# Reordered TensorE work in the four mixer turns of a hybrid encoder step: first memory keys in a bank of their own, value products moved

## The diff under test

Three places move in a mixer turn. The first half of the memory keys (`U_MK0`) is made in bank 7 and no longer in bank 0, so it waits for the last square roots that read bank 7 and not for the copies in bank 0, and ScalarE copies it before the exponentials of tile 0. The values of tile 2 are multiplied right after the transposes of VR, ahead of GR's projection. The second memory values are made ahead of the values of tile 3. The number of matmuls, copies and transfers stays as it was.

```diff
-            def memory_keys(i, u, slot):
+            def memory_keys(i, to, slot):
 
                 pe.wait_ge(w_landed[slot], i * 32 + 32)
-                pe.wait_ge(in_taken, room(i, u))
                 for c in range(C):
-                    m = pe.matmul(bank[u % 2][:, 0:MEM], wring[:, slot, c], memn[:, c], start=c == 0, stop=c == C - 1)
+                    m = pe.matmul(to[:, 0:MEM], wring[:, slot, c], memn[:, c], start=c == 0, stop=c == C - 1)
                 m.then_inc(in_done, 1)
...
                 scores(i, 0)
-                memory_keys(i, U_MK0, S_MK0)
+                pe.wait_ge(drms_ready, i * 2 + 1)
+                memory_keys(i, bank[7], S_MK0)
                 project(i, QR, room(i, U_QR), first=U_QR)
...
                 values(i, 0)
-                memory_keys(i, U_MK1, S_MK1)
+                pe.wait_ge(in_taken, room(i, U_MK1))
+                memory_keys(i, bank[U_MK1 % 2], S_MK1)
                 turn(i, 1)
...
                 turn_values(in_sbuf(i, U_VR + 1), room(i, U_VRT + 1))
+                values(i, 2)
                 project(i, GR, room(i, U_GR))
                 scores(i, 4)
-                values(i, 2)
                 memory_values(i, 0, S_MV0, i * 16 + 16)
                 turn(i, 3)
+                memory_values(i, 1, S_MV1, i * 32 + 32)
                 values(i, 3)
-                memory_values(i, 1, S_MV1, i * 32 + 32)
                 turn(i, 4)
...
+                act.wait_ge(mk_stored, i * 16 + 16)
+                unit(made(i, U_MK0), mkT[:, 0], bank[7][:, 0:MEM])
                 exps(0)
-                act.wait_ge(mk_stored, i * 16 + 16)
-                unit(made(i, U_MK0), mkT[:, 0], bank[U_MK0 % 2][:, 0:MEM])
                 unit_T(made(i, U_QR), qrT, first=U_QR)
```

## The program it belongs to

```python
# one layer; x_prompt has 512 rows, x_sample 32 rows, D_MODEL = 1024, memory 256 rows, 4 heads of each kind
hn = rmsnorm(x, g_mix)
qd, kd, vd, qr, kr, vr, gr = project_mixer(hn, w_in)
od  = diff_core(qd, kd, vd, qpos, pos, lam, mask)       # differential attention, block by block of 128 queries
S, orr = lax.scan(ret_chunk, S0, (qr, kr, vr))          # retention
mixed = concat([diff_post(od, lam_init, g_da), ret_post(orr, gr, g_ret)])
x = x + mixed @ w_out
mk, mv = mem_kv(mem, g_mem, w_xk, w_xv)                 # mn @ w_xk, mn @ w_xv
x = x + cross_attn(rmsnorm(x, g_cross), mk, mv, w_xq, w_xo)
x = x + peer(rmsnorm(x, g_ffn), w_pq, pk1, pk2, u_tab, v_tab)
y = rmsnorm(x, g_final)
```

## Baseline

| | |
|---|---|
| median of 3 runs | 2023.47 us (2023.16 to 2024.3) |
| span of the profiled execution | 2023.0 us |
| TensorE matmuls busy | 1946.8 us, 96% |
| VectorE, ScalarE, GpSimd busy | 1340.5, 792.4, 1050.8 us |
| mean granted TensorE clock | 0.991 |

### Profiler output for the unedited kernel

How to read it: one execution, slowest core, us unless ns; L and a number is a source line. 1 busy time by engine, 2 the same in 40 slices (tenths; PEclk the granted TensorE clock), 3 DMA queues, 4 the chain that set the end, 5 groups by cost and what they waited for, 6 DMA issues and landing times.

```text
span 2023.0 us, 38113 instructions
## 1 busy us (share of the span) xinstructions
PE 1946.8 (96%) x13886; PEld 1902.8 (94%) x13886; DVE 1340.5 (66%) x2454; ACT 792.4 (39%) x1330; POOL 1050.8 (52%) x812
## 2 busy tenths in 40 slices
PE   4999999898999899999999999999999999999998
PEld 4889898887998899999999999999999999999998
DVE  6443534444379879999899652122258999999997
ACT  5344434333343544434434443343333333333332
POOL 3221212323332577477677687700068888888860
PEclk9999999899999999999999999999999999999998
DMA  5544432032165243444444444465469999999992
GB/s 202 175 140 157 143 129 96 22 115 73 54 201 169 66 134 129 141 128 133 138 128 135 136 128 135 153 227 201 161 228 356 382 387 388 382 389 388 387 393 106
DMA packets 186962, 391.23 MB, mean 193 GB/s; under 512 B 31600, under 2 KB 100880, under 8 KB 186768
## 3 DMA queue, kind: packets, MB, share of 16 engines
q1 hardware_dynamic: 146064, 306.22, 44.3%
q0 software_dynamic: 40832, 84.26, 11.3%
HBM read 322.25 MB, written 68.09 MB: 193 GB/s over the span
## 4 chain that ended last, share of the span: by engine, by line
PE 93%; DVE 3%; ACT 2%; issue 1%; POOL 1%; DMA 0%; DVEq 0%; ACTq 0%; SPq 0%
PE bank L926 28%; PE bank L928 28%; PE bank L927 28%; PE bank L999 1%; PE bank L1310 1%; PE bank L1239 1%; PE bank L990 1%; PE bank L1211 1%; PE bank L1044 1%; DVE rmo L2019 1%; PE bank L1013 1%; DVE mixedT L1880 0%; POOL h_lo L781 0%; ACT u_hi L1434 0%; DVE sq_sum L1851 0%
## 5 line engine op out<-in xcount | busy, mean ns | idle before, releaser
L926 PE MATMUL bank<-h_hi,u_hi 128*128 128x272 f32 x3136 | 915.6, 292 | 28.8 <-DVE h_lo L1874 9.4
L928 PE MATMUL bank<-h_hi,u_lo 128*128 128x272 f32 x3136 | 911.2, 291 | 0.0
L927 PE MATMUL bank<-h_lo,u_hi 128*128 128x272 f32 x3136 | 905.7, 289 | 0.0
L926 PEld LDWEIGHTS bank<-h_hi,u_hi 128*128 128x128 f32 x3136 | 594.0, 189 | 37.9 <-issue 15.2
L927 PEld LDWEIGHTS bank<-h_lo,u_hi 128*128 128x128 f32 x3136 | 594.9, 190 | 0.4
L928 PEld LDWEIGHTS bank<-h_hi,u_lo 128*128 128x128 f32 x3136 | 593.2, 189 | 0.0
L833 POOL DMA_INDIRECT scratch_gates<-total,gidx x384 | 440.5, 1147 | 166.7 <-issue 115.1
L765 POOL TENSOR_TENSOR u_lo<-wring,u_hi 128x1024 fp32r<-128x1024 f32 x72 | 178.0, 2472 | 477.8 <-ACT u_hi L1434 390.1
L1707 ACT ACTIVATE u_hi<-wring 128x1024 fp32r<-128x1024 f32 x271 | 286.5, 1058 | 343.5 <-PE bank L928 273.1
L2140 DVE TENSOR_TENSOR u_lo<-wring,u_hi 128x1024 fp32r<-128x1024 f32 x252 | 310.0, 1232 | 160.2 <-ACT u_hi L1707 132.4
L926 PE MATMUL bank<-w_hi,u_hi 128*128 128x384 f32 x1016 | 339.6, 334 | 0.0
(11 more groups left out here) (296 smaller groups left out, 1687.3 us busy)
## 6 DMA issues: line engine op xcount, KB each, us to landing
wring<-in_u SPq DMA_DIRECT2D x128, 512.0 KB, 3.7
wring<-in_v SPq DMA_DIRECT2D x128, 512.0 KB, 6.8
scratch_act<-actb SPq DMA_DIRECT2D x128, 272.0 KB, 2.1
scratch_gates<-zeros SPq DMA_DIRECT2D x64, 384.0 KB, 4.6
g<-scratch_gates SPq DMA_DIRECT2D x32, 768.0 KB, 11.0
a<-scratch_act SPq DMA_DIRECT2D x31, 768.0 KB, 8.2
wring<-in_w_in SPq DMA_DIRECT2D x28, 512.0 KB, 3.7
wring<-in_w_x SPq DMA_DIRECT2D x24, 512.0 KB, 5.2
```

Of the source, the lines that this page charges most:

```text
L926: pe.matmul(out, whi, xhi, start=first, stop=False)
L927: pe.matmul(out, whi, xlo, start=False, stop=False)
L928: return pe.matmul(out, wlo, xhi, start=False, stop=last)
```

## On the chip

The kernel now needs 0.7% less time.

The changed kernel takes 2009.08 us, the median of 4 runs (2007.0 to 2010.68), against 2023.32 us (2022.97 to 2024.3) for the kernel before: ratio 0.993, 95% interval 0.9919 to 0.9942, about 14.2 us. The profiled executions differ by 14.9 us (spans 2023.0 and 2008.2 us).

The account below looks back on a forecast made before the run. TensorE was taken as the path, 93% of the chain that ended last. Removed mixer waits summed to 2.4 + 1.5 + 2.3 + 4.3 + 1.1 = 11.6 us, less 1.5 us for waits elsewhere: 2013.4 us, range 2009.5 to 2018.5.

Parts of the forecast that it names:

- the price of a removed stop: TensorE's waits in the four mixer turns: gains counted from recorded wait times, 2.4 + 1.5 + 2.3 + 4.3 + 1.1 = 11.6 us.
- the copy that QR's second half waited for: Mixer turns, second half of QR: memory keys made in bank 7 and copied first, so its 2.4 us wait goes.
- the two copies that the second memory values now cover: Mixer turns: copy of tile 3's transposed weights, all 4.3 us, and the second memory values' own copy, 1.1 us.
- The memory keys, now waiting for the square root of bank 7: Mixer turns: memory keys wait for bank 7's last square root, not the values' copy (2.5 us); counted 1.5 us.
- Tile 2's values: Mixer turns, where GR waited for the copy of VR: tile 2's values fill 2.3 of 2.8 us.
- Taken off for waits elsewhere: Whole kernel: 1.5 us deducted for waits that come up elsewhere; nearly all the gain should reach the end.
- The feared slower case: Every mixer turn: tile 3's values 3.7 us later, TensorE waits for VectorE's mask; about 2026.7 us; slower had 0.03.

## Looking back

### Why the direction was right and the size too small

**Main cause.** The kernel became 14.2 us faster because TensorE, which is the path, lost 13.1 us of recorded stops in the four mixer turns (five waits for ScalarE copies) and got only about 1.6 us of new ones. A removed stop gave back more than its idle time, and one of them took a stretch at half clock with it. By the starts of the same products the changed kernel was 15.2 us ahead when the mixer ended, and 14.9 us at the end. Each part alone bears this out in its trace: with the second memory values moved alone the four turns were 8.4 us shorter, with the memory keys alone 4.6 us, with tile 2's values alone 1.7 us.

**The step that failed** is the price of a removed stop. The prediction gave each of the five waits back at its recorded idle time at most, and put what comes with a stop at nothing. Two terms were too small by that, 3.8 us in all: the copy that QR's second half waited for (2.4 us counted, 3.2 measured) and the two copies that the second memory values now cover (5.4 counted, 8.4 measured). Of the 3.8 us, 2.1 are lost overlap and slow starts around the stops, and 1.7 are half clock behind the longest one.

**What was right.** The prediction took the gain to be the stops that vanish, worked out by wait, and it held that almost nothing would come back later, since what follows is bound by TensorE. It forecast 2013.4 us with 2009.5 as the lower end; 2009.08 us was measured, from runs of 2007.0, 2007.5, 2010.6 and 2010.7 us. Two of the four terms came out as said. The memory keys, now waiting for the square root of bank 7, save 1.4 us where 1.5 was counted. Tile 2's values give 2.3 us in the full change (10.7 us from GR's start on, less the 8.4 us of the second memory values alone), as forecast. That size is partly luck: the prediction had them fill 2.3 of the 2.8 us in which GR waited, but they fill all of it, 0.7 us in each of the first three turns; in the last turn only 0.2 us is left, since TensorE waits 0.5 us longer there for the low halves that GpSimd makes for the output's first product. And they give it only with the other part. In the old order they stood where TensorE waits for ScalarE to finish the last tile's exponentials and copy tile 3's weights; taken from there alone, they leave that stop longer (5.6 us in place of 4.3), and the second memory values have to fill it.

**First term too small: QR's second half.** The copy of the memory keys that it waited for was counted by the wait's idle time, 2.4 us, and gave 3.2 us. A stop costs more than its idle time: the tail of the matmul before it is no longer overlapped, and the first ones after it are slow. In the timeline of the kernel before, in the second turn,

```profile
136.31 0.28 PE L928 MATMUL bank<-h_hi,u_lo 128*128 128x272 f32 x1
137.44 0.39 PE L926 MATMUL bank<-h_hi,u_hi 128*128 128x272 f32 x1 [0.85 <-ACT mkT L1488]
137.67 0.29 PE L927 MATMUL bank<-h_lo,u_hi 128*128 128x272 f32 x1
```

the idle time is 0.85 us, but the starts are 1.13 us apart where 0.13 is usual, and the start after that comes 0.23 us on; together 1.1 us more than without a stop. That is what the changed kernel saves there from QR's start to KR's. Before:

```profile
133.22 0.48 PE L926 MATMUL bank<-h_hi,u_hi 128*128 128x272 f32 x1
...
141.36 0.37 PE L926 MATMUL bank<-h_hi,u_hi 128*128 128x272 f32 x1
```

and after, 7.03 us in place of 8.14:

```profile
130.78 0.48 PE L926 MATMUL bank<-h_hi,u_hi 128*128 128x272 f32 x1
...
137.81 0.37 PE L926 MATMUL bank<-h_hi,u_hi 128*128 128x272 f32 x1
```

The Trainium skill, "TensorE: Matmul & The Clock Gate", section "Step-by-step: what each phase is for", says that the drain of one matmul overlaps the fill of the next in a stream; the first part of the extra cost, about 0.16 us here, agrees with it.

**Second term too small: the second memory values.** The waits that they cover, for the copy of tile 3's transposed weights and for their own copy, were counted as 4.3 + 1.1 = 5.4 us and gave 8.4. Of the 3.0 us missing, 1.3 are the same hidden cost (eight stops, 0.16 us each). The other 1.7 us are the clock. In the profiled execution of the kernel before, TensorE ran at half the granted clock for 3.4 us right behind the longest stop, 2.2 us; the work there took 6.29 us, and 4.56 us in the changed kernel, which has no stop there and full clock. Shortening that stop to 0.69 us from ScalarE's side alone, with TensorE's order as before, also left the clock full, and saved 3.15 us: 1.5 of stop and 1.6 of clock. But the link is not one to one. Four traces have a stop of 2.2 to 2.6 us at this place, and three of them half clock behind it; the fourth, the changed kernel with its last turn put back, has a stop of 2.62 us and full clock, and gave back 2.8 us rather than 4.6. None of the three traces without the long stop has half clock there. So the change takes away an occasion for a loss of 1.7 us, not a loss of every run, and that part of the 14.9 us depends on the execution. What decides it in a given execution the runs don't show. A second place shows the same: all seven traces have a stop of 2.6 us near 695 us (in the kernel before), and four of them have half clock behind it. The Trainium skill, same page, section "What's actually happening", says that the throttled clock is the default, which activity releases; the traces agree in so far as half clock comes behind stops.

**Taken off for waits elsewhere.** The prediction took off 1.5 us for waits that come up elsewhere. The longer wait for GpSimd, 0.5 us, is already inside the 2.3 us of tile 2's values. Behind the mixer 0.4 us is lost, not in new waits but in three steps of 0.1 us where stretches at half clock end. So the forecast 11.6 - 1.5 = 10.1 us stands against 3.2 + 1.4 + 2.3 + 8.4 - 0.4 = 14.9 us in the traces. Without the 1.7 us of clock it would have been about 13.2 us, which by estimate is 2023.3 - 13.2 = 2010.1 us, inside the range.

**The feared slower case** was that tile 3's values, a memory product or 3.7 us later, would delay VectorE's masking of the retention scores and make TensorE wait. Measured from GR's start, tile 3's values end only 1.9 us later in the first three turns (15.3 us in place of 13.4), since the stop and tile 2's values ahead of them are gone, and the retention scores are ready 2.0 us sooner. VectorE's slack shrank from both ends, but was not used up. Its waits for the retention scores before, 50 to 350 us:

```profile
DVE im L1971 <- PE bank L1094: 20.5, 4, 5.7
```

and after:

```profile
DVE im L1972 <- PE bank L1095: 3.1, 3, 1.0
```

Where VectorE had stood ready 20.5 us for the scores, it now stands 3.1 us; TensorE has no wait for the mask in either kernel's list of waits.

### What to carry to other kernels

Count a stop of the engine on the path by the starts of the instructions around it against their usual spacing, not by its recorded idle time: here a stop cost 0.16 to 0.26 us more than its idle time, where that was 0.3 to 0.9 us. Look at the granted clock behind the longest stops, here those of 2.2 to 2.6 us, and treat what is lost there as a loss of some executions. And where two stops lie one behind the other, removing the first alone may only lengthen the second: tile 2's values moved alone gave 1.7 of the 2.3 us that they gave together with the move that removes the stop behind them.

### What was not expected of the hardware

The granted clock fell behind stops of 2.2 to 2.6 us, and not each time: near 333 us in three of four traces with such a stop, near 695 us behind the same 2.6 us stop in four of seven traces, among them the kernel before and not the kernel with tile 2's values moved alone. Such draws are worth 1.7 and 2.6 us here, and half clock in two early stretches put two executions 2.9 and 3.0 us behind. That is enough to hide any one of the smaller parts of this change in a single run.
